# Split slots and split order of two FFNs, place of a bias-table product, and place of the FFN's inverse-root multiply in a 14-phase transformer kernel

## The edit

1. Streams of the third and fourth FFN (`lead == 4`, `extra` given): the first units take slots 2, 3 and the two extras, and later bodies take (0, 1, 2, 3) instead of (2, 3, 0, 1). The output projections ahead of them take (2, 3, 0, 1). In their body 1 the splits of units 2 and 3 move ahead of steps of the body.
2. Second mixer: the matmuls of the bias table go between units 3 and 4 of body 0 (before: after the last unit of body 0), and the multiplies by the inverse root of units 3 and 4 come before the split of the next body's first unit.
3. All mixers: the first unit on normalised input waits for `v_ready` tile by tile, not for all eight. Third mixer: this unit's split comes before the normalisation.
4. All FFNs: GpSimd's multiply by the inverse root is gone. The product is linear in it, so it is applied where the down projection leaves PSUM. Ahead of the first two mixers this is an extra VectorE instruction (through `hf`); otherwise a multiply stands where a copy stood. The square of the last tile of the third FFN's result is then read from the multiplied tile instead of PSUM.

```diff
@@ -79,8 +79,8 @@
                       (7, 8): (0, 1, 2, 3, 0, 1, 2)}[per, K] if split is None else split
         self.first = self.split
         if extra is not None:
-            self.first = (0, 1, None, None, 2)[:per]
-            self.split = {4: (2, 3, 0, 1), 5: (3, 0, 1, 2, 1)}[per]
+            self.first = {4: (2, 3, None, None), 5: (0, 1, None, None, 2)}[per]
+            self.split = {4: (0, 1, 2, 3), 5: (3, 0, 1, 2, 1)}[per]
         self.bank = {4: (0, 1, 2, 3), 5: (0, 1, 2, 3, 0), 6: (0, 1, 2, 3, 0, 1), 7: (0, 1, 2, 3, 0, 1, 2)}[per]
         self.n0 = Stream.units_before
         self.last, Stream.newest = Stream.newest, self
@@ -887,10 +888,12 @@
                     k.split_lo(dve, st, u, j)
                 if prev and not units and j < after.early:
                     k.split_lo(dve, after, 0, j)
+            if isinstance(p, int) and p == 0:
+                dve_scaled(dve, 3)
+                dve_scaled(dve, 4)
             slot(0)
             if isinstance(p, int) and p == 0:
-                for j in (3, 4, 5):
-                    dve_scaled(dve, j)
+                dve_scaled(dve, 5)
             if tail:
                 dve_scores(dve, p - 1, 6)
                 dve_scores(dve, p - 1, 7)
@@ -983,6 +986,15 @@
             last = pe.transpose(bank[6][:, P * n:P * n + P], prob[:, s % 4, P * n:P * n + P], k.ident[:])
         last.then_inc(M.p_tr, 1)
 
+    def pe_table(pe):
+
+        pe.wait_ge(M.tab_in, 48)
+        pe.wait_ge(M.evac, 3)
+        pe.matmul(bank[6][0:8, 0:HALF_W], buckets[0:32, 0:8], buckets[0:32, 8:8 + HALF_W], start=True, stop=True)\
+          .then_inc(M.tab_mm, 1)
+        pe.matmul(bank[7][0:8, 0:DIST - HALF_W], buckets[0:32, 0:8], buckets[0:32, 8 + HALF_W:8 + DIST], start=True,
+                  stop=True).then_inc(M.tab_mm, 1)
+
     def pe_pv_pair(pe, p, i):
 
         pe.wait_ge(M.p_ev, 8 * p + 2 * i + 2)
@@ -993,6 +1005,9 @@
                               probT[:, hh, P * n:P * n + P], start=n == 0, stop=n == i) for hh in range(2)]
         for l in last:
             l.then_inc(M.pv, 1)
+
+    def v_ready(pe):
+        return lambda f: pe.wait_ge(S.v_ready, site.v0 + f + 1)
 
     def pe(pe, c, after):
         def body(p, units, prev, tail):
@@ -1012,15 +1027,13 @@
                     if j == 0:
                         k.first_products(pe, c, site, [bank[b][:] for b in FIRST_BANK[:2]])
                     return
-                if isinstance(u, int) and u == 1 and j == 0:
-                    pe.wait_ge(S.v_ready, site.v0 + DT)
-
                 back = next(b for b in range(1, PER + 1) if st.bank[(j - b) % PER] == st.bank[j])
                 wait(pe, M.evac, PER * u + (j - back + 1))
                 if isinstance(u, int) and u == 0:
                     k.unit_product(pe, st, 0, j, bank[FIRST_BANK[j]][:], k.HL, site.u, True, True)
                 else:
-                    k.unit_product(pe, st, u, j, bank[st.bank[j]][:], k.HL, site.v, True, True)
+                    k.unit_product(pe, st, u, j, bank[st.bank[j]][:], k.HL, site.v, True, True,
+                                   v_ready(pe) if isinstance(u, int) and u == 1 and j == 0 else None)
             unit(0)
             if tail:
                 pe_pv_pair(pe, p - 1, 3)
@@ -1044,6 +1057,8 @@
                 pe_pv_pair(pe, p, 0)
                 pe_score_pair(pe, p, 2)
                 pe_probT(pe, p, 3)
+            if isinstance(u, int) and u == 0:
+                pe_table(pe)
             unit(4)
             if prev:
                 pe_probT(pe, p, 4)
@@ -1056,12 +1071,6 @@
                 pe_pv_pair(pe, p, 2)
                 pe_probT(pe, p, 7)
         body(-1, True, False, False)
-        pe.wait_ge(M.tab_in, 48)
-        pe.wait_ge(M.evac, 3)
-        pe.matmul(bank[6][0:8, 0:HALF_W], buckets[0:32, 0:8], buckets[0:32, 8:8 + HALF_W], start=True, stop=True)\
-          .then_inc(M.tab_mm, 1)
-        pe.matmul(bank[7][0:8, 0:DIST - HALF_W], buckets[0:32, 0:8], buckets[0:32, 8 + HALF_W:8 + DIST], start=True,
-                  stop=True).then_inc(M.tab_mm, 1)
         pe.wait_ge(M.tab_sum, 2)
         body(0, True, True, False)
         with pe.Fori(1, N - 1) as p:
@@ -1160,7 +1169,7 @@
             u = p + 1
 
             def slot(j):
-                if units and not (isinstance(u, int) and u == 0 and j < st.early):
+                if units and not (isinstance(u, int) and (u == 0 and j < st.early or u == 1 and j == 0)):
                     k.split_hi(act, st, u, j)
                 if prev and not units and j < after.early:
                     k.split_hi(act, after, 0, j)
@@ -1206,6 +1215,7 @@
                 act_awT(act, p, 1)
                 act_sig(act, p, 5)
         evac(act, 0, 1)
+        k.split_hi(act, st, 1, 0)
         k.normal_act(act, site, 0, DT)
         body(0, True, True, False)
         with act.Fori(1, N - 1) as p:
@@ -1351,6 +1361,7 @@
         dve.wait_ge(M.mask_loaded, 16)
         for j in range(PER - 1):
             dve_scaled(dve, j)
+        k.split_lo(dve, st, 1, 0)
         k.normal_dve(dve, site, 0, DT)
         dve_scaled(dve, PER - 1)
         body(0, True, True, False)
@@ -1434,14 +1448,13 @@
                     if j == PER - 1:
                         k.unit_product(pe, st, 0, j, bank[FIRST_BANK[j]][:], k.HL, site.u, True, True)
                     return
-                if isinstance(u, int) and u == 1 and j == 0:
-                    pe.wait_ge(S.v_ready, site.v0 + DT)
-                else:
+                if not (isinstance(u, int) and u == 1 and j == 0):
                     back = next(b for b in range(1, PER + 1) if st.bank[(j - b) % PER] == st.bank[j])
                     wait(pe, M.evac, PER * u + (j - back + 1))
                 if isinstance(u, int) and u == 1 and j == 3:
                     pe.wait_ge(M.evac, PER)
-                k.unit_product(pe, st, u, j, bank[st.bank[j]][:], k.HL, site.v, True, True)
+                k.unit_product(pe, st, u, j, bank[st.bank[j]][:], k.HL, site.v, True, True,
+                                   v_ready(pe) if isinstance(u, int) and u == 1 and j == 0 else None)
             unit(0)
             if tail:
                 pe_awT(pe, p - 1, 6)
@@ -1515,11 +1528,11 @@
     GU2 = Stream(t["w_ffn2_gu"], FT // 2, 4, 8)
     DN2 = Stream(t["w_ffn2_down"], 4, 4, 11)
     IN2 = Stream(t["w_in_even_2"], 4, 6, 8)
-    OUT2 = Stream(t["w_out_even_2"], 2, 4, 8, early=True)
+    OUT2 = Stream(t["w_out_even_2"], 2, 4, 8, early=True, split=(2, 3, 0, 1))
     GU3 = Stream(t["w_up_2a"], FT // 2, 4, 8, extra=26)
     DN3 = Stream(t["w_down_2a"], 4, 4, 11)
     IN3 = Stream(t["w_in_odd_2"], 4, 5, 8, extra=8)
-    OUT3 = Stream(t["w_out_odd_2"], 2, 4, 8, early=True)
+    OUT3 = Stream(t["w_out_odd_2"], 2, 4, 8, early=True, split=(2, 3, 0, 1))
     GU4 = Stream(t["w_up_2b"], FT // 2, 4, 8, extra=18)
     DN4 = Stream(t["w_down_2b"], 4, 4, 11, split=(0, 1, 2, 1))
 
@@ -1862,11 +1875,23 @@
             up(0, 0)
 
             def body(i, ip):
-                for j in range(4):
-                    if not (isinstance(i, int) and site.lead == 4 and j < 2):
-                        split_hi(act, st, i, j)
-                    (lambda: gate(ip, 1), lambda: up(ip, 1), lambda: gate(i, 0), lambda: up(i, 0))[j]()
-            body(1, 0)
+                split_hi(act, st, i, 0)
+                gate(ip, 1)
+                split_hi(act, st, i, 1)
+                up(ip, 1)
+                split_hi(act, st, i, 2)
+                gate(i, 0)
+                split_hi(act, st, i, 3)
+                up(i, 0)
+            if site.lead == 4:
+                split_hi(act, st, 1, 2)
+                gate(0, 1)
+                up(0, 1)
+                split_hi(act, st, 1, 3)
+                gate(1, 0)
+                up(1, 0)
+            else:
+                body(1, 0)
             with act.Fori(2, st.bodies) as i:
                 body(i, i - 1)
             split_hi(act, after, 0, 0)
@@ -1905,7 +1930,7 @@
                                              ALU.add).then_inc(S.conv_done, 1)
 
             def product(i, b):
-                dve.wait_ge(S.scaled_done, f0 + 2 * i + b + 1)
+                dve.wait_ge(S.silu_done, f0 + 2 * i + b + 1)
                 dve.wait_ge(S.mm_done, st.done(i, 2 * b + 1))
                 if not isinstance(i, int) or i > 0:
                     dve.wait_ge(S.a_ready, f0 + 2 * i + b - 1)
@@ -1916,28 +1941,36 @@
                 dve.tensor_tensor(tile_of(L, ab + 2 * i + b), prod[:, b], tile_of(H, ab + 2 * i + b).bitcast(F32),
                                   ALU.subtract).then_inc(S.a_ready, 1)
 
-            def split(i, j):
-                if not (isinstance(i, int) and site.lead == 4 and j < 2):
-                    split_lo(dve, st, i, j)
-
             gate(0, 0)
             taps(0, 0)
             product(0, 0)
 
             def body(i, ip):
-                split(i, 0)
+                split_lo(dve, st, i, 0)
                 gate(ip, 1)
                 low(ip, 0)
```

(64 more changed lines are left out.)

## The computation

```python
def _rmsnorm(x, g):
    y = xf * lax.rsqrt(jnp.mean(xf * xf, axis=-1, keepdims=True) + EPS)
    return (y * g)

def _swiglu(h, w_gu, w_down):                 # first two FFNs, added to x with factor 0.5
    g, u = jnp.split(h @ w_gu, 2, axis=-1)
    return (jax.nn.silu(g) * u) @ w_down

def conv_ffn(h, w_up, w_conv, b_conv, w_down):  # last two; rms_norm of the result is added to x
    g, u = jnp.split(h @ w_up, 2, axis=-1)
    g = causal_dwconv(g, w_conv) + b_conv.astype(g.dtype)
    return (jax.nn.silu(g) * u) @ w_down

# even mixer, attention branch (rel_bias: 32 buckets x 8 heads)
bias = rel_bias[t5_bucket(jnp.clip(rel, 0, span) * dilation)]
logits = logits + jnp.transpose(bias, (2, 0, 1))[None, None]
```

## Baseline

| | |
|---|---|
| median of 3 runs | 2534.14 us (2532.8 to 2534.89) |
| profiled execution | 2534.05 us, span 2532.1 us |
| PE (TensorE matmul) busy | 2374.5 us, 94% |
| DVE (VectorE) busy | 1345.5 us, 53% |
| ACT (ScalarE) busy | 992.2 us, 39% |
| POOL (GpSimd) busy | 364.4 us, 14% |
| POOL L1959 silu_g<-silu_g,rstd | 88 times, 1294 ns each, 113.8 us |
| chain that ended last | PE 80%, DVE 9%, issue 4%, ACT 3% |

### One profiled run, no edit

The page is one execution under the profiler, slowest core; times in us unless marked ns, Lnnn a source line. Parts: engine busy times, 40 slices in busy tenths (PEclk is TensorE's granted clock), DMA queues, the critical chain, the costliest instruction groups (busy, mean ns, idle before and its releaser), DMA issues.

```text
span 2532.1 us, 31274 instructions
## 1 busy us (share of the span) xinstructions
PE 2374.5 (94%) x10780; PEld 1902.5 (75%) x10780; DVE 1345.5 (53%) x1828; ACT 992.2 (39%) x1478; POOL 364.4 (14%) x281
## 2 busy tenths in 40 slices
PE   8999999999998799999989989999987967999998
PEld 6888887677776688888867677887875746788787
DVE  5444335565655544443445475554269985655423
ACT  4222225656666432232234443333233434433322
POOL 0111002334443011110000011110011220211100
PEclk9999999999999899999999999999998978999999
DMA  4233322222222123233222122223211112122231
GB/s 163 93 99 108 102 73 87 102 80 80 70 70 95 50 92 99 94 112 101 69 84 92 59 83 92 99 92 113 86 68 58 59 34 67 67 99 91 100 107 51
DMA packets 61604, 217.77 MB, mean 86 GB/s; under 512 B 7600, under 2 KB 12208, under 8 KB 61536
## 3 DMA queue, kind: packets, MB, share of 16 engines
q1 hardware_dynamic: 60368, 214.76, 25.5%
q10 hardware_dynamic: 1168, 2.12, 0.3%
HBM read 214.73 MB, written 2.12 MB: 86 GB/s over the span
## 4 chain that ended last, share of the span: by engine, by line
PE 80%; DVE 9%; issue 4%; ACT 3%; SPq 2%; DMA 1%; POOL 1%; DVEq 0%; ACTq 0%; POOLq 0%
PE bank L1666 25%; PE bank L1668 25%; PE bank L1667 25%; DVE m_acc L1258 3%; SPq L190 2%; DMA raw<-in_w_in 1%; DVE wL L1659 1%; PE bank L551 1%; DVE m_later L1245 1%; PE bank L541 1%; PE bank L527 1%; ACT m_prob L240 0%; PE bank L598 0%; PE bank L973 0%; PE bank L983 0%
## 5 line engine op out<-in xcount | busy, mean ns | idle before, releaser
L1666 PE MATMUL bank<-H,wH 128*128 128x512 f32 x3012 | 1207.8, 401 | 66.3 <-DVE wL L1659 28.1
L1667 PE MATMUL bank<-L,wH 128*128 128x512 f32 x3012 | 1187.3, 394 | 0.0
L1668 PE MATMUL bank<-H,wL 128*128 128x512 f32 x3012 | 1186.4, 394 | 0.0
L1659 DVE TENSOR_TENSOR wL<-raw,wH 128x1024 fp32r<-128x1024 f32 (+1 forms) x357 | 489.1, 1377 | 667.4 <-ACT wH L1654 667.4
L1666 PEld LDWEIGHTS bank<-H,wH 128*128 128x128 f32 x3012 | 575.0, 191 | 202.5 <-issue 50.4
L1667 PEld LDWEIGHTS bank<-L,wH 128*128 128x128 f32 x3012 | 575.7, 191 | 121.1 <-issue 4.3
L1668 PEld LDWEIGHTS bank<-H,wL 128*128 128x128 f32 x3012 | 574.1, 191 | 122.8
L1654 ACT ACTIVATE wH<-raw 128x1024 fp32r<-128x1024 f32 (+1 forms) x357 | 391.4, 1105 | 273.0 <-PE bank L1668 221.5
L1959 POOL TENSOR_TENSOR silu_g<-silu_g,rstd 128x512 f32<-128x512 f32 x88 | 113.8, 1294 | 886.8 <-ACT silu_g L1848 473.2
L1859 ACT ACTIVATE H<-prod 128x512 f32 (+1 forms) x88 | 55.7, 632 | 262.7 <-DVE prod L1912 262.7
L1892 DVE TENSOR_TENSOR gate_s<-bank,rstd 128x512 f32<-128x512 f32 x88 | 60.7, 690 | 99.0 <-PE bank L1668 95.9
(11 more groups left out here) (255 smaller groups left out, 1752.7 us busy)
## 6 DMA issues: line engine op xcount, KB each, us to landing
raw<-in_w_ffn_gu SPq DMA_DIRECT2D x88, 512.0 KB, 3.4
raw<-in_w_in SPq DMA_DIRECT2D x56, 512.0 KB, 4.2
raw<-in_w_ffn_down SPq DMA_DIRECT2D x32, 704.0 KB, 4.2
raw<-in_w_up_2a SPq DMA_DIRECT2D x44, 512.0 KB, 3.4
raw<-in_w_up_2b SPq DMA_DIRECT2D x44, 512.0 KB, 3.4
raw<-in_w_in_even SPq DMA_DIRECT2D x24, 512.0 KB, 4.7
raw<-in_w_down_2a SPq DMA_DIRECT2D x16, 704.0 KB, 4.2
raw<-in_w_down_2b SPq DMA_DIRECT2D x16, 704.0 KB, 4.1
```

Source lines behind the costliest of these rows:

```text
L1659: dve.tensor_tensor(w_l, raw_at(st, j), w_h.bitcast(F32), ALU.subtract).then_inc(S.lo_done, 1)
L1666: pe.matmul(out, w_h, xh[:, k0 + k], start=start and k == ks[0], stop=False)
L1667: pe.matmul(out, w_h, xl[:, k0 + k], start=False, stop=False)
L1668: last = pe.matmul(out, w_l, xh[:, k0 + k], start=False, stop=stop and k == ks[-1])
```

## Measured

New time over old: 0.9898, so faster.

| | before | after |
|---|---|---|
| median | 2533.74 us (4 runs, 2532.8 to 2534.89) | 2508.23 us (4 runs, 2505.93 to 2509.6) |
| ratio | | 0.9898, 95% interval 0.9881 to 0.9915 |
| profiled span | 2532.1 us | 2505.3 us |
| TensorE busy | 2374.5 us, 94% | 2369.5 us, 95% |
| GpSimd busy | 364.4 us | 251.1 us |

A forecast was written before the change was run, and what follows sets the result against it. TensorE was taken to set the end. Terms -4.7 - 6.3 - 7.2 - 5 + 2 = -21 us, with 1 taken off for hidden waits, gave 2514 us, range 2506 to 2523.

The forecast's parts named there:

- Where the gain can lie: FFN loops: TensorE is never idle, so taking GpSimd's multiply away gives nothing there; gains only from gaps between stages.
- From FFN to down projection: Hand-off to the down projection: with slots (0, 1, 2, 3) the first unit waits for unit 1 alone, ending two gaps: -6.3 us.
- Bias table of the second mixer: Second mixer: with the table's matmuls two units earlier, the 7.18 us of idle TensorE is hidden: -7.2 us.
- Body 1 of the last two FFNs: Splits of units 2 and 3 moved ahead of elementwise steps should be ready, ending two 2.35 us gaps: -4.7 us.
- Half clock behind each stop: After the gaps the clock is low: 2.2 us behind the table, some 3 for the four smaller gaps, -5 us.
- Third mixer: The 9.75 us gap shortens, but TensorE waits instead for the next unit's split behind convolution taps: 0 to +1 us.
- The way to the other side: VectorE's multiplies delay statistics and splits at hand-offs, third mixer starts at lower clock: about 2541 us; chance of slower 0.02.
- Extra multiplies: Extra multiplies of about 0.7 us, and the square behind one of them: +1 to +2 us.

## Review

### Why the prediction was right in its direction and size, and wrong on one cause

The main cause of the 25.5 us (0.9898 of before, interval 0.9881 to 0.9915): five stops of TensorE at the edges of stages went (7.18 us in the second mixer, and 2.35 and 3.17 us in each of the last two FFNs, 18.2 us in all), and with each the stretch at half clock behind it. In one-part kernels and by stages of the trace, the slots alone gave 5.1 us in each of the last two FFNs (10.2), the bias table alone 9.5 in the second mixer, the multiply alone 3.1 and 3.8 in these two FFNs (6.9). These three make 26.6 of the 28.1 us by which the second mixer and the last two FFNs are shorter in the changed kernel's trace; the new order of splits alone gave 1.7, and about 0.9 beside the rest. The traced execution as a whole gained 26.8 us: the first mixer took 2.0 us more, within its scatter, the third mixer 0.6, the first two FFNs 0.2, and the start took 1.4 less. The medians differ by 25.5.

- **Where the gain can lie.** Said: only in gaps at the edges, as TensorE is never idle in the FFN loops. Right: the loop did 774 matmuls in 175 us before and after.
- **From FFN to down projection.** Said: the down projection's first unit of weights overlaps the slots of the last up-projection units, so its split into high and low parts waits for their last matmul; new slots end both stops of 3.17 us. Right: with the slots alone the split started before the last unit was through, the hand-off ran at 46 matmuls in 10 us, and both stops were gone.
- **Bias table of the second mixer.** Said: with its matmuls two units earlier, its sum, transfers and the split behind them are hidden, 7.2 us. Right: with the table alone no stop is left there. What the second mixer gained beyond, 10.3 us in the whole change against 9.5 with the table alone, lies within what this stage varies by: the same code took 222.67 us in another trace and 223.77 in this one.
- **Body 1 of the last two FFNs** (the second group of four weight units). Said: two stops of 2.35 us, because splits stand behind elementwise steps; moving the splits ends them. This step failed. With the order alone stops of 1.40 and 0.84 us stood one and two passes later, and the kernel took 0.9995 of before (0.9985 to 1.0006). What ended them was what the prediction called worth nothing: GpSimd's multiply of 1.29 us stood in the chain silu, multiply, product, high part, split. With the multiply moved and the order old, the stops were gone, in the kernel before and in the changed one. The error in reading: TensorE's wait was put down to VectorE's split, and the split's own wait was not followed back; the timeline named GpSimd ahead of the product. That FFN loops are saturated does not hold for their first passes.
- **Is it the chain or a slower VectorE?** With GpSimd multiplying beside it into an unread tile, VectorE's splits stayed slow (1372 ns against 1225) and the stop still went; the two FFNs took 0.3 and 0.4 us more than with the multiply gone. So it was the place in the chain. The Trainium skill, GPSIMD Engine Reference, section Specifications, has GpSimd's interfaces to SBUF shared with VectorE, with contention for VectorE instructions with two SBUF inputs. The trace agrees for the split, which has two such inputs: 18 splits that ran beside GpSimd's multiply took 1.51 us, 17 that did not 1.23. The gate's multiply, with one input from PSUM, took 691 ns with and without GpSimd at work, but it never ran beside it, so no run shows what such an instruction would suffer.
- **Half clock behind each stop.** Said: 2.2 us behind the bias table's stop and some 3 behind the four smaller, 5 in all. The first was right (9.5 us gained for a stop of 7.18, so 2.3 more), the second mis-sized: 5.07 us were gained for each stop of 3.17 (1.9 more, twice), and 3.84 in the fourth FFN for a stop of 2.35 (1.5 more; the third FFN's 3.07 has 0.76 given back in it, so it is the same). That is 6.8 for the four and 9.1 in all. Windows of 2 us right behind a stop of 3.17 show the stretch: clock 0.54 and 0.60, 4 and 7 matmuls in 2 us each, then 11 at 1.00. The prediction had no such windows for these stops and set less than half of the table's cost for each. The Trainium skill, TensorE: Matmul & The Clock Gate, section "What's actually happening", has the array at 1.2 GHz when it was idle and at 2.4 when busy; the trace's clock of about 0.5 behind the stops and 1.00 in the loops agrees.
- **Third mixer.** Said: waiting tile by tile gains nothing, as the next unit's split stands behind the same VectorE work, 0 to +1 us. Right: the stop of 9.75 us became six of about 0.4 and one of 7.12, 9.6 in all, and the stage went from 250.69 to 251.26 us, within its scatter.
- **The way to the other side.** Said: VectorE's multiplies might delay statistics and splits at the hand-offs, and the third mixer might start at a lower clock, 2541 us. Of this only the one later sum of squares was seen (next point). The third mixer's first unit on normalised input ran at clock 1.00; behind the stop of 7.12 us the clock was 0.50, as it was behind the stop of 9.75 before.
- **Extra multiplies.** Said: +1 to +2. The later sum of squares cost 0.76 us once (the wait 2.17 us instead of 1.41), and the first two down projections 0.1 each: about 1.

The timeline of the third mixer's entry after the change shows what the last stop waits for, the next unit's split behind seven convolution taps on VectorE:

```profile
1892.00 5.47 DVE L1268 SCALAR_TENSOR_TENSOR m_acc<-m_gp,cols,m_acc 128x512 f32<-128x512 f32 x7
1897.39 1.22 DVE L1672 TENSOR_TENSOR wL<-raw,wH 128x1024 fp32r<-128x1024 f32 x1
...
1898.76 0.77 PE L1679 MATMUL bank<-H,wH 128*128 128x512 f32 x1 [7.12 <-DVE wL L1672]
```

So 2514 us was 6 us too high, of which 4 us are the clock term, 5 instead of 9; the rest lies within the first mixer's scatter. The first mixer's time, which moved between 508.8 and 515.3 us in traces of unchanged code, is an uncertainty as large as the whole miss. That the gain of body 1 came out was luck: another part of the same change had the effect that was expected of the new order.

### What to carry to other kernels

Where the busiest engine waits for a split or a copy, follow that instruction's own idle time back until an engine stands there that nobody counted: a 1.29 us step of a nearly idle engine can hold the bottleneck. When a ring changes its tile size between phases, order the slots so that the first large tile overlaps the units that finish first. Price a stop of TensorE by its length and by the matmuls in short windows behind it, and price one-part kernels by stages of the trace when their whole times differ by less than the runs scatter.

### What the runs showed of the hardware

Some stops of TensorE cost more than their length, others just their length. Behind the stops of 2.35, 3.17 and 7.18 us the clock was about 0.5 for some 3.5 to 6 us, which cost 1.5 to 2.3 us more. Behind one of 1.40 us it stayed at 1.00, with 9 and 11 matmuls in the next two stretches of 2 us, and so it did through six waits of 0.4 us within 9 us:

```profile
1533.00:1535.00 2.00, 2.00 (x9) 1.63 (x10) 1.36 (x3) 0.81 (x1) 0.00 (x0) 1.00 0.41 106
1535.00:1537.00 2.00, 2.00 (x11) 1.64 (x10) 1.24 (x2) 0.56 (x2) 0.00 (x0) 1.00 0.39 156
```

```profile
1882.00:1891.00 9.00, 6.53 (x22) 3.40 (x21) 8.73 (x14) 4.80 (x8) 0.00 (x0) 1.00 0.05 18
```

The first fence is from the kernel with the new order of splits alone, the second from the changed kernel. At the same place, the first mixer's entry, a stop of 2.29 us left the clock at 1.00 and one of 2.34 us did not, and the runs do not show why. First the changed kernel with the old order, with its stop ending at 413.73, then the kernel with the multiply alone moved, with its stop ending at 413.17:

```profile
413.00:415.00 2.00, 1.27 (x6) 1.09 (x7) 1.96 (x4) 0.76 (x3) 2.00 (x2) 1.00 0.98 397
415.00:417.00 2.00, 2.00 (x10) 1.65 (x9) 1.97 (x2) 2.00 (x4) 1.92 (x3) 1.00 0.13 47
```

```profile
413.00:415.00 2.00, 1.83 (x4) 1.49 (x5) 1.96 (x4) 1.34 (x3) 2.00 (x3) 0.53 0.70 285
415.00:417.00 2.00, 2.00 (x7) 1.61 (x6) 1.93 (x3) 1.80 (x3) 1.92 (x2) 0.61 0.04 8
```

The full clock behind the shorter stops fits what the order alone gave in the third FFN: a stop of 2.35 us that cost 3.84 became stops of 1.40 and 0.84 at full clock, 1.6 us less, and 1.4 was measured. In the fourth FFN the stops were the same (1.42 and 0.87), and up to the down projection so was the gain (1.40 us), but only 0.3 was left at its end: behind the unchanged stop of 3.17 us there, the clock was 0.50, 0.50 and 0.57 in three stretches of 2 us in that kernel, against 0.74, 0.50 and 0.91 in the kernel before, and this part took 1.1 us longer. So the same stop cost 1 us more in one trace than in the other.

That the first mixer's time scatters by 6 us over traces of the same code was not expected either; what sets it was not looked into.
